# A hybrid decoder layer on eight cores: narrower window products, a two-part broadcast of the gate vector, and the last 512 outputs cut as 384 and 128

**Profiler page.** The page is one execution under the profiler, slowest core; times in us unless marked ns, Lnnn a source line. Parts: engine busy times, 40 slices in busy tenths (PEclk is TensorE's granted clock), DMA queues, the critical chain, the costliest instruction groups (busy, mean ns, idle before and its releaser), DMA issues.

```text
span 544.5 us, 6967 instructions; the slowest of 8 cores (541.3 to 544.5 us)
## 1 busy us (share of the span) xinstructions
PE 513.8 (94%) x2568; PEld 423.0 (78%) x2568; DVE 261.5 (48%) x403; ACT 231.4 (42%) x308; POOL 298.1 (55%) x427
## 2 busy tenths in 40 slices
PE   2389999999999999999999999999999999999984
PEld 0278688888888888888888888888878888887543
DVE  3898866234424254516532643265326316326525
ACT  0577676443264335533452245234514273353220
POOL 1564545864386659585690679056903685494400
PEclk9999999999999999999999999999999999999999
DMA  8999324744066343943571265134341542339792
GB/s 237 335 341 277 111 73 155 221 157 163 18 186 222 117 156 100 295 141 116 181 232 39 92 214 180 40 116 155 91 141 40 159 164 85 100 111 296 211 293 88
DMA packets 26340, 87.78 MB, mean 161 GB/s; under 512 B 2882, under 2 KB 3138, under 8 KB 26308
## 3 DMA queue, kind: packets, MB, share of 16 engines
q1 hardware_dynamic: 26308, 87.35, 50.4%
HBM read 86.81 MB, written 0.52 MB: 160 GB/s over the span
## 4 chain that ended last, share of the span: by engine, by line
PE 90%; DMA 4%; DVE 2%; POOL 1%; ACT 1%; issue 0%; SPq 0%; DVEq 0%; POOLq 0%
PE pair L1075 15%; PE pair L1077 15%; PE pair L1076 15%; PE ows L1222 8%; PE ows L1075 5%; PE ows L1077 5%; PE ows L1076 5%; PE tbs L1277 4%; PE tbs L1212 3%; PE pair L1136 3%; DMA raw_tail<-w_units 3%; PE ows L1100 3%; DMA xt<-x 2%; PE pair L1143 1%; PE tbs L1126 1%; PE tbs L1285 1%
## 5 line engine op out<-in xcount | busy, mean ns | idle before, releaser
L664 POOL TENSOR_TENSOR w_lo<-raw,w_hi 128x256 fp32r<-128x256 f32 x336 | 245.3, 767 | 172.5 <-ACT w_hi L497 172.3
L1075 PE MATMUL pair<-u,w_hi 128*128 128x512 f32 x352 | 139.8, 397 | 0.0
L1077 PE MATMUL pair<-u,w_lo 128*128 128x512 f32 x352 | 137.3, 390 | 0.0
L1076 PE MATMUL pair<-u,w_hi 128*128 128x512 f32 x352 | 137.2, 390 | 0.0
L871 DVE SCALAR_TENSOR_TENSOR cv<-pair,par,cv 128x1023 f32<-128x1023 f32 (+2 forms) x72 | 92.0, 1279 | 25.7 <-ACT cv L559 24.0
L497 ACT CAST w_hi<-raw 128x1024 fp32r<-128x1024 f32 x85 | 86.2, 1043 | 23.7 <-DMA raw<-w_units 23.7
L1077 PEld LDWEIGHTS pair<-u,w_lo 128*128 128x128 f32 x352 | 66.1, 188 | 14.0
L1075 PEld LDWEIGHTS pair<-u,w_hi 128*128 128x128 f32 x352 | 66.1, 188 | 13.4 <-issue 0.2
L1076 PEld LDWEIGHTS pair<-u,w_hi 128*128 128x128 f32 x352 | 66.2, 188 | 13.2 <-issue 0.2
L898 DVE TENSOR_TENSOR xw<-tbs,wdec 128x512 f32<-128x512 f32 x32 | 20.6, 685 | 92.8 <-PE tbs L1212 92.8
L568 ACT ACTIVATE cv<-cv 128x1024 f32<-128x1024 f32 x24 | 25.3, 1060 | 81.8 <-DVE cv L871 81.7
(11 more groups left out here) (187 smaller groups left out, 626.6 us busy)
## 6 DMA issues: line engine op xcount, KB each, us to landing
raw<-w_units SPq DMA_DIRECT2D x92, 512.0 KB, 4.4
w_win<-w_windows SPq DMA_DIRECT2D x24, 512.0 KB, 6.8
w_sc<-w_mod SPq DMA_DIRECT2D x16, 512.0 KB, 18.1
raw_tail<-w_units SPq DMA_DIRECT2D x12, 512.0 KB, 7.8
xt<-x SPq DMA_DIRECT2D x8, 512.0 KB, 10.2
wm<-w_mod_gate SPq DMA_DIRECT2D x8, 512.0 KB, 5.1
bg_row<-rows SPq DMA_DIRECT2D x3, 256.0 KB, 6.0
x_own<-x SPq DMA_DIRECT2D x1, 512.0 KB, 9.2
```

The costliest lines, as they stand in the source:

```text
L664: last = g_.tensor_tensor(lo_unit(n)[:, j, cs], raw_unit(n)[:, j, cs], hi_unit(n)[:, j, cs], ALU.subtract)
L1075: mm(bank, s_hi, m_hi, start=start, stop=False)
L1076: mm(bank, s_hi, m_lo, start=False, stop=False)
L1077: return mm(bank, s_lo, m_hi, start=False, stop=stop)
```

**Timings so far.**

- Median of the runs: 548.53 us (547.64 to 548.8)
- Profiled execution, its own time: 546.73 us
- Span of its slowest core (core 6): 544.5 us; the eight cores 541.3 to 544.5 us
- TensorE busy: 513.8 us, 94% of the span, 2568 instructions
- VectorE, ScalarE, GpSimd busy: 48%, 42%, 55%
- TensorE on the chain that ended last: 90% of the span
- Window products (L1222): 384 instructions, 46.5 us busy
- Gate broadcast (L1314): 4 instructions, 1.9 us busy
- Output products from L1239 on: 40 instructions, the last 256 columns in 16 of them

**Computes.**

```python
mod = c @ w_mod + b_mod                      # one vector: shift, scale, gate
u = layer_norm(x) * (1 + scale) + shift
proj = u @ w_in                              # z, x/B/C, dt, sc_b, sc_c, sc_x, sc_g
xbc = silu(causal_depthwise_conv(xbc, w4))   # 4 taps; split into x, B, C
y = ssd_scan(x * dt, dt * a, B, C) + d_skip * x
y_a = rms_norm_by_group(y * silu(z)) @ w_branch_a
v = causal_depthwise_conv(sc_c * sc_x, w3)   # 3 taps
y_b = (silu(sc_g) * sc_b * v) @ w_branch_b
g_a, g_b = split(sigmoid(u @ w_gate + b_gate))
mixed = (g_a * y_a + g_b * y_b) @ w_out
out = layer_norm(2 ** 0.25 * x + gate * mixed) * ln_g + ln_b
```

**Modification.** The window products of C leave out column 0, those of SCC and SCX columns 0 and 1, and so do the copy and the multiplication behind the latter; where the columns stand in PSUM stays as it was. `acc_g` is split by VectorE into an fp32r high part `acc_hi` (in the place of the second modulation buffer) and a low part `acc_lo` (in the place of `acc_g`), and the broadcast becomes, for each half, two products of a fp32r copy of `ones`, which GpSimd makes at the start. The last 512 outputs are cut as 384 and 128, and `bn_stats` runs on pieces of 128 columns, eight in all; the semaphore values behind them follow.

```diff
-QUARTER = 256
+PIECES = ((0, 4), (4, 3), (7, 1))
+C_FROM, SC_FROM = 1, 2
+    acc_lo = place("acc_lo", [P, D], F32R, at=xt_at + 24576)
+    acc_hi = place("acc_hi", [P, D], F32R, at=mod_at + 4096)
+    ones_r = place("ones_r", [P, P], F32R)
-    stats = place("stats", [P, 2, 2, 6])
+    stats = place("stats", [P, 8, 6])
-    last_columns = tb[tfill[("mT", 0)] % 2][:, 0:QUARTER]
+    last_columns = tb[tfill[("mT", 0)] % 2][:, 0:P]
...
-                    a_.copy(scc[:, i % 2, :], ow[o % 2][:, 0:WIN]).then_inc(o_free[o % 2], 1)
+                    a_.copy(scc[:, i % 2, SC_FROM:WIN], ow[o % 2][:, SC_FROM:WIN]).then_inc(o_free[o % 2], 1)
...
+            g_.tensor_copy(ones_r[:], ones[:]).then_inc(consts, 1)
...
                     v.tensor_tensor(acc_g[0:1, :], acc_g[0:1, :], rows[0:1, :], ALU.add).then_inc(gate_s, 1)
+                    dve.wait_ge(gate_s, KT + 1)
+                    v.tensor_scalar(acc_hi[:], acc_g[:], 1.0, None, ALU.mult).then_inc(gate_s, 1)
+                    dve.wait_ge(gate_s, KT + 2)
+                    v.tensor_tensor(acc_lo[:], acc_g[:], acc_hi[:], ALU.subtract).then_inc(gate_s, 1)
...
-                    v.tensor_tensor(prod[:, 0:WIN], prod[:, 0:WIN], scc[:, i % 2, :], ALU.mult).then_inc(v_s, 1)
+                    v.tensor_tensor(prod[:, SC_FROM:WIN], prod[:, SC_FROM:WIN], scc[:, i % 2, SC_FROM:WIN], ALU.mult).then_inc(v_s, 1)
...
-                    for first, groups, before in ([(0, 2, 0)] if b == 0 else [(2, 1, 4), (3, 1, 7)]):
-                        h = slice(QUARTER * first, QUARTER * (first + groups))
-                        dve.wait_ge(last_s, max(first, 1))
+                    for piece in ((0,) if b == 0 else (1, 2)):
+                        first, groups = PIECES[piece]
+                        before = first + 2 * piece
+                        h = slice(P * first, P * (first + groups))
+                        dve.wait_ge(last_s, piece + 1)
...
                         for k in range(first, first + groups):
-                            v.bn_stats(stats_e[:, k, :], res[:, QUARTER * k:QUARTER * (k + 1)]).then_inc(fin_s, 1)
+                            v.bn_stats(stats_e[:, k, :], res[:, P * k:P * (k + 1)]).then_inc(fin_s, 1)
...
+                    cs = slice(C_FROM if kind == "C" else SC_FROM, WIN)
                     for k in range(KT):
-                        last = mm(bank[:, 0:WIN], w_win[:, w % WIN_RING, P * k:P * (k + 1)], u_win[:, k, :],
+                        last = mm(bank[:, cs], w_win[:, w % WIN_RING, P * k:P * (k + 1)], u_win[:, k, cs],
                                   start=k == 0, stop=k == KT - 1)
...
-                    low, high, half = slice(0, QUARTER), slice(QUARTER, HALF), KT // 2
+                    low, high, half = slice(0, HALF - P), slice(HALF - P, HALF), KT // 2
...
-                    pe.wait_ge(gate_s, KT + 1)
+                    pe.wait_ge(consts, 8)
+                    pe.wait_ge(gate_s, KT + 3)
                     for b in range(2):
-                        mm(t_bank(t + b)[:], ones[:], acc_g[:, HALF * b:HALF * (b + 1)], start=True, stop=True
-                           ).then_inc(t_filled, 1)
+                        bank, h = t_bank(t + b), slice(HALF * b, HALF * (b + 1))
+                        mm(bank[:], ones_r[:], acc_hi[:, h], start=True, stop=False)
+                        mm(bank[:], ones_r[:], acc_lo[:, h], start=False, stop=True).then_inc(t_filled, 1)
```

More of the change, by code:

```diff
@@ L257, in build @@
     std_e = place("std_e", [P, 2])
-    stats_e, mv_e, rstd_e = stats[:].rearrange("p a b c -> p (a b) c"), mv[:, 0, :], rstd[:, 0:1]
+    stats_e, mv_e, rstd_e = stats[:], mv[:, 0, :], rstd[:, 0:1]
     assert top[0] <= nc.sbuf_usable_end, (top[0], nc.sbuf_usable_end)
@@ L476, in _ @@
                 h = slice(HALF * b, HALF * (b + 1))
-                sp.wait_ge(fin_s, 12 + b)
+                sp.wait_ge(fin_s, 16 + b)
                 sp.dma_start(out[:, h], ob[:, h]).then_inc(out_s, 16)
@@ L637, in _ @@
             a_.activation(std_e[:, 0:1], eps[:, 0:1], ACT.Sqrt, bias=eps[:, 0:1], scale=1.0).then_inc(std_s, 1)
-            act.wait_ge(fin_s, 11)
+            act.wait_ge(fin_s, 15)
             a_.activation(std_e[:, 1:2], mv_e[:, 1:2], ACT.Sqrt, bias=eps[:, 0:1], scale=1.0).then_inc(std_s, 1)
@@ L757, in x_stats @@
                 for k in range(2):
-                    v.bn_stats(stats[:, c % 2, k, :], xt[:, c, HALF * k:HALF * (k + 1)]).then_inc(ln_s, 1)
+                    v.bn_stats(stats[:, 2 * (c % 2) + k, :], xt[:, c, HALF * k:HALF * (k + 1)]).then_inc(ln_s, 1)
                 dve.wait_ge(ln_s, 3 * c + 2)
-                v.bn_aggr(mv[:, c, :], stats[:, c % 2, :, :].rearrange("p a b -> p (a b)")).then_inc(ln_s, 1)
+                v.bn_aggr(mv[:, c, :], stats[:, 2 * (c % 2):2 * (c % 2) + 2, :].rearrange("p a b -> p (a b)")).then_inc(ln_s, 1)
             def add_mod(kt):
@@ L1036, in _ @@
                     wait_t_read(dve, tfill[("gate", 0)] + b)
-                    for first, groups, before in ([(0, 2, 0)] if b == 0 else [(2, 1, 4), (3, 1, 7)]):
-                        h = slice(QUARTER * first, QUARTER * (first + groups))
-                        dve.wait_ge(last_s, max(first, 1))
-                        v.scalar_tensor_tensor(out=res[:, h], in0=last_columns if first == 3 else ows[:, h], scalar=0.5, in1=acc_g[:, h],
+                    for piece in ((0,) if b == 0 else (1, 2)):
[3 more added lines that the diff above has]
+                        dve.wait_ge(last_s, piece + 1)
+                        v.scalar_tensor_tensor(out=res[:, h], in0=last_columns if piece == 2 else ows[:, h], scalar=0.5, in1=acc_g[:, h],
                                                op0=ALU.mult, op1=ALU.mult).then_inc(fin_s, 1)
@@ L1046, in _ @@
                         for k in range(first, first + groups):
-                            v.bn_stats(stats_e[:, k, :], res[:, QUARTER * k:QUARTER * (k + 1)]).then_inc(fin_s, 1)
-            dve.wait_ge(fin_s, 10)
+                            v.bn_stats(stats_e[:, k, :], res[:, P * k:P * (k + 1)]).then_inc(fin_s, 1)
+            dve.wait_ge(fin_s, 14)
             v.bn_aggr(mv_e, stats_e.rearrange("p a b -> p (a b)")).then_inc(fin_s, 1)
-            dve.wait_ge(fin_s, 11)
+            dve.wait_ge(fin_s, 15)
             dve.wait_ge(late_in, 32)
```

**Predicted.** TensorE was taken to bound the kernel until 487.6 us, then a TensorE stream behind a weight transfer and a VectorE chain. 0.80 + 0.55 + 1.04 = 2.4 us, from 548.53 to 546.1 us; range 545.0 to 547.7.

**Outcome.** About level: a run takes 0.36% less time than it did.

The changed kernel takes 546.16 us in the median (544.93 to 547.46, nine runs), the kernel before 547.76 us beside it (547.07 to 549.28). The ratio is 0.9964, with an interval of 0.9949 to 0.9979: 2.0 us less, between 1.1 and 2.8. This is the ratio of the means; the two medians differ by 1.6 us. The forecast was 2.4 us less and 546.1 us.

The account below looks back on a forecast made before the run.

Parts of the forecast that it names:

- The broadcast: Gate's broadcast on TensorE: four float32 instructions, 1.72 us, become four fp32r products, 0.92 us; gain 0.80 us.
- Its cover: VectorE's 2.77 us of idling ahead of `y_lo`, said to hide the two split steps, some 2.05 us.
- two later banks: Without the idle time ahead of it, `y_lo` would be late by up to 2 us, and two later banks too.
- The window products: C one column narrower, SCC and SCX two; gain taken as 0.55 us together, lower bound nothing.
- so I stay with the slope: Window products priced at 0.84 to 0.94 ns per column, since 64-column products stand 105 ns apart, below the 110.8 wanted.
- the second rival: Weight loads set the pace of the window products: their gain is zero, total 1.84 us, 546.7 us; chance 0.10.
- the sign of the slope: Sign of being right: window jobs of 16 products take 1.77 us.
- The output end: Last outputs cut as 384 and 128: work moves into the wait for WO 1's weights, last steps shorten; 1.04 us.
- no wait to hide in: Rival: WO 2's added 0.86 us delays the rest, tail gains only 0.2; total 1.55 us, 547.0 us; chance 0.14.
- ready together: VectorE and TensorE both free at about 536.7 us; VectorE busy with the 384 columns at the last product's end means wrong.
- The weights did follow TensorE's earlier start: Opposing rival: last weights land when before, 1.35 us saved ahead becomes waiting, only the tail remains; 547.5 us; chance 0.09.
- The odd start: Rival: C's operand beginning on an odd word costs 14.1 us, 560.3 us, or by VectorE's ratio 3.3, 549.5; chance 0.05.

Follow-up runs that it names:

- split_late: Changed kernel with the gate vector's rounding copy made four times, not once; window 0 to broadcast 323.44 us, broadcast to transposes 84.44, as in the changed kernel.
- half_weights: Changed kernel, all window products at 64 columns, C loading only 64 of 128 weight columns; window 0 to broadcast 320.59 us, broadcast to transposes 83.74.
- widths_128_112: Changed kernel with window products of 128 columns for C, 112 for SCC and SCX; window 0 to broadcast 323.31 us, broadcast to transposes 84.41.
- wo2_256: Changed kernel with WO 2 at 256 columns again and its other 128 done in WO 3; ratio to the kernel before 0.9994 (0.9976 to 1.0013).
- odd_even: Changed kernel with C's window products on columns 0 to 130, SCC and SCX on 1 to 130; window 0 to broadcast 323.44 us, broadcast to transposes 84.44.
- widths_64_96: Changed kernel with window products of 64 columns for C, 96 for SCC and SCX; window 0 to broadcast 323.43 us, broadcast to transposes 84.38.

**Why the prediction was right, and where not.**

**The broadcast** was right: 0.80 us forecast, 0.82 measured, by four products 0.23 us apart. **Its cover** was mis-sized. The two VectorE steps were put at 0.75 and 1.20 us by rows with float32 results, the second of a step on one partition only the earlier trace rows; with fp32r results on 128 partitions they took 1.12 and 1.65, and filled the whole 2.77 us where 2.05 were reckoned. The trace of the kernel before held a nearer row for the second, a subtraction that makes a low part of the same size (ns):

```profile
L788 DVE TENSOR_TENSOR w_lo<-raw,w_hi x1: 1771/1771/1771, 56.5 to 56.5; 128x1024 fp32r<-128x1024 f32 x1
```

"Without that cover `y_lo` would be late" was true, split_late shows, but "and with it two later banks" was not: 3.5 us cost nothing. That the broadcast is asked for 20 us later held.

**The window products** are the term that failed: 0.55 us forecast, 0.27 by the chain (384 x 0.7 ns, from 112.5 to 111.8 each) and 0.22 by the distances (0.20 and 0.02). The step at fault is "so I stay with the slope". The slope of 0.84 ns per column was read between 132 and 256 columns; from 131 down to 64 it doesn't hold. There the second rival, that the loads set the pace, is what the runs show, as far as half_weights tells loads from rows of the result, and 132 columns lay just where the two meet: sixteen products took 1.79 us where 1.77 was to be the sign of the slope. Two rows had misled. The 108.8 ns at 128 columns came from transposes; a window product of 128 columns takes 111.9 (widths_128_112). The records of their weight loads differ, first those of transposes, then those of window products, in the changed kernel:

```profile
L1223 PEld LDWEIGHTS tbs<-ident,cv x184: 137/141/144, 78.4 to 496.1; 128*128 128x128 f32 x184
```

```profile
L1234 PEld LDWEIGHTS ows<-u_win,w_win x384: 187/191/192, 79.3 to 452.1; 128*128 128x128 f32 x192
```

141 ns against 191; that this is why transposes are cheaper is likely, but not shown. And the 105 ns at 64 columns is the mean of a run of eight whose first distance is short. On the same chain the first two of the eight, and two inside the run, take

```profile
190.63 0.17 PE tbs L1285 x2
190.80 0.22 PE tbs L1285 x2
```

Inside the run a product of 64 columns takes the same 112 ns. So there was one floor, and the row that was read as being below it lay on it.

**The output end** was right in kind: 1.04 us forecast on core 6, a core with the wait, 0.99 measured in the mean over eight cores, up to the end of `bn_aggr`. That these two agree is partly luck. Core 6 stood at 13.48 us, so that 1.04 less would be 12.44; most cores, with no wait left, are now at 12.01, and the core of the kernel before that had no wait stood at 12.19. The mean thus gained 0.81 us by waits that went and 0.18 by the shorter last steps, for 0.83 and 0.21 forecast. Its two sources were as put: work moved into a wait (wo2_256 gives it back), and shorter last steps. Without a wait `bn_aggr` starts 11.93 us behind WO 2 before and 11.64 after, 0.29 less, and ends 0.18 less, where 0.2 was forecast. The rival of no wait to hide in is thus no rival of the mean but the state of single cores: before the change one core of eight had no wait, after it seven (five to seven in the other executions with 384 columns). VectorE and TensorE were forecast ready together; VectorE was the later one, by 0.14 us, since the 384 columns' statistics end after TensorE's last product. The prediction had named this as a sign of being wrong. TensorE's timeline of the changed kernel at that point, then VectorE's, core 3:

```profile
534.60 1.06 PE L1251 MATMUL tbs<-raw_tail,m_f 128*128 128x128 f32 x8
535.49 0.61 PE L1251 MATMUL tbs<-raw,m_f 128*128 128x128 f32 x4
```

```profile
536.24 0.27 DVE L1051 SCALAR_TENSOR_TENSOR res<-tbs,acc_g 128x128 f32<-128x128 f32 x1
...
537.20 0.37 DVE L1062 BATCH_NORM_AGGREGATE mv<-stats 128x2 f32<-128x48 f32 x1
```

The last piece begins as soon as the statistics before it allow, and TensorE's last four products, from 535.49 us on with 0.61 us together, had ended at 536.10. The three last steps took 0.96 us (536.24 to 537.20) for the 1.06 forecast, `bn_aggr` the forecast 0.38. The sixteen products of 128 columns were forecast at 1.74 us by the same row of transposes; eight of them take 0.89 (534.60 to 535.49), 111 ns each, so they took some 1.79.

**The other rivals.** The weights did follow TensorE's earlier start: with 1.0 us saved ahead of them the distance from the transposes to WO 2 stays at 37.7 us in the mean, and the wait did not grow. The odd start cost nothing (odd_even). The Trainium skill's rule on pairs of words (page "Vector Engine (DVE) Microarchitecture Reference", section "5.2 Measured stream behaviour on trn2"), which it states for VectorE and whose 1.30 ns it measured on pairs of words that begin on an odd word, would by the prediction's estimate have cost 3.3 us on C here; 111.9 ns at both starts shows none of it on TensorE, whose pace here follows the weight block.

The forecast of 546.1 us is within 0.1 of the measured 546.16. That is partly luck: it was counted from 548.53 us, the median of three runs, and the nine runs of the same kernel have their median at 547.76, 0.8 lower. From there the forecast gain would have led to 545.4. The base too high and the gain too large (2.4 for 1.6 between the medians, 2.0 between the means) cancel. Of the gain, the 0.3 us too much for the windows is the only miss of size in the sum.

**What to carry to other kernels.**

Take the price of a narrower product from rows with the same weight load: near the width where load and columns meet, the columns that go save almost nothing. Read that price inside a run of products, or with the instruction that follows: the mean of a short run can hide what the next one pays back. Give work that can run early to a wait that stands on the chain, and look at the other engine's chain behind it, which becomes the bound. When a change is worth less than the cores differ by, read it as distances within each core, since the time of the slowest core of eight can't show it.

**What was not expected of the hardware.**

In a stream of float32 products with 128 x 128 weight blocks, one follows the other by some 112 ns at any width from 64 to 131 columns, and by 58 ns at 64 columns with 64 weight columns. VectorE's one-operand step of 1024 elements took 1.12 us with an fp32r result, where the row with a float32 result had 0.75; the operands of the two differ as well, so that the type of the result isn't shown to be the reason. Cores of one execution differ by up to 2.5 us at the first window product and by more than 1 us between the last prefix tile and WO 2; in wo2_256 one core needed 40.6 us for that stretch where the others took 37.2 to 38.7, in widths_64_96 one needed 40.5, and each was the slowest of its eight (546.3 and 544.5 us). Both had waited at the same place, at the transposes and products behind the last prefix tile: core 7 of wo2_256 for 1.1 us on ScalarE and 0.9 on GpSimd, core 5 of widths_64_96 for 0.9 and 0.9. Right behind these waits the granted clock of TensorE was 0.50, the lower of its two levels (1.2 in place of 2.4 GHz), and a product of 512 columns took 0.43 us in place of 0.23. In core 7 of wo2_256, the stage of 498 to 499 us (columns as in the earlier trace rows) and one product on the chain:

```profile
498.00:499.00 1.00, 1.00 (x4) 0.71 (x4) 0.00 (x0) 0.00 (x0) 0.00 (x0) 0.50 0.92 229
```

```profile
498.31 0.43 PE ows L1087
```
